# A two-layer trunk with its layer loop written out and its first loads reordered

### What does this kernel compute?

```python
DEPTH = 2; SEQ = 512; D_MODEL = 1024           # one core, float32
def reference(x, ...):                           # (1, 512, 1024)
    for l in range(DEPTH):
        x = x + mixer_block(rmsnorm(x, norm_mix[l]), w_in[l], b_forget[l], g_ret[l], g_sb[l], g_fox[l], w_out[l], pos)
        x = x + hier_moe(rmsnorm(x, norm_ffn[l]), w_group[l], b_group[l], w_router[l], b_router[l],
                         w_gate[l], w_up[l], w_down[l])
    return rmsnorm(x, norm_final)

def mixer_block(h, w_in, b_forget, ...):
    proj = h @ w_in                              # 1024 x 3461: q, k, v and gate of 6 retention heads,
                                                 # q, k, v of 5 stick-breaking and 5 forgetting heads
    o_ret = head_group_norm(retention(rotary(q), rotary(k), v), g_ret) * silu(gate)
    log_f = log_sigmoid(f_logit + b_forget)
    o_sb, o_fx = causal_block_mixers(...)        # then head_rms_norm with g_sb, g_fox
    return concat(o_ret, o_sb, o_fx) @ w_out

def hier_moe(h, ...):                            # top-1 of 4 groups, top-2 of its 8 experts
    hid = silu(xb @ w_gate[e]) * (xb @ w_up[e])  # 1024 x 512 each, 32 experts
    return gate-weighted sum of hid @ w_down[e]
```

### What does the change do?

Every engine's hardware loop over layers becomes a loop of the program that builds the kernel, so each layer has its own instructions and constant semaphore targets. The loops inside the experts stay. The copy `par` is gone: operations read `par_all[:, l]`. The staged constants and the six bias loads are issued behind the second weight piece of the first layer, the two loads of gains stay ahead of the weights, and VectorE builds its constant matrices after the first four weight splits.

```diff
-        par = sb("par", [P, N_PARAM])
...
-        g = {k: par[:, v] for k, v in PARAM.items()}
+        g = [{k: par_all[:, l, v] for k, v in PARAM.items()} for l in range(DEPTH)]
...
             sp.dma_start(cst[:, :], const[:, 0:N_CONST]).then_inc(const_loaded, 16)
-            sp.dma_start(work[:, 0:N_STAGED], const[:, N_CONST:]).then_inc(staged_loaded, 16)
             for l in range(DEPTH):
-                sp.dma_start(par_all[:, l, 0:4 * KD], gains[l, :, :]).then_inc(param_loaded, 16)
-                for name, src in (("b_forget", b_forget), ("b_group", b_group), ("b_router", b_router)):
-                    sp.dma_start(par_all[:, l, PARAM[name]], src[l, :].partition_broadcast(P)).then_inc(param_loaded, 16)
+                sp.dma_start(par_all[:, l, 0:4 * KD], gains[l, :, :]).then_inc(gains_loaded, 16)
+
+            def load_biases():
+
+                sp.dma_start(work[:, 0:N_STAGED], const[:, N_CONST:]).then_inc(staged_loaded, 16)
+                for l in range(DEPTH):
+                    for name, src in (("b_forget", b_forget), ("b_group", b_group), ("b_router", b_router)):
+                        sp.dma_start(par_all[:, l, PARAM[name]], src[l, :].partition_broadcast(P)).then_inc(param_loaded, 16)
...
-            with sp.Fori(0, DEPTH) as l:
+            for l in range(DEPTH):
...
                     if n == 1:
 
                         sp.wait_ge(combined, NT + l * NT)
+                        if l == 0:
+                            load_biases()
                         sp.dma_start(cos_sin[:, :], rope).then_inc(rope_loaded, 16)
...
-            with act.Fori(0, DEPTH) as l:
+            for l in range(DEPTH):
...
-                act.wait_ge(par_ready, l + 1)
+                if l == 0:
+                    act.wait_ge(gains_loaded, 16 * DEPTH)
...
             v.memset(zeros[:, :], 0.0).then_inc(zero_set, 1)
-            v.wait_ge(const_loaded, 16)
-            v.wait_ge(staged_loaded, 16)
-            v.tensor_copy(ident_b, c["ident"])
...
-            v.wait_ge(param_loaded, 16 * 4 * DEPTH)
+
+            def constant_mats():
+
+                v.wait_ge(const_loaded, 16)
+                v.wait_ge(staged_loaded, 16)
+                v.tensor_copy(ident_b, c["ident"])
...
+                v.wait_ge(param_loaded, 16 * 3 * DEPTH)
+
             for t in range(NT):
                 v.wait_ge(x_loaded[t], 16)
-            with v.Fori(0, DEPTH) as l:
+            for l in range(DEPTH):
                 base[0], count[0] = l * V_STEPS, 0
-                v.tensor_copy(par[:, :], par_all[:, bass.ds(l, 1), :].rearrange("p a n -> p (a n)")).then_inc(par_ready, 1)
-                v.wait_ge(par_ready, l + 1)
                 v.wait_ge(squared, l * 2 * NT + NT)
                 mean_rsqrt(l, 1, NT, D)
                 for t in range(NT):
                     normalise(t)
+                if l == 0:
+                    v.wait_ge(gains_loaded, 16 * DEPTH)
                 for t in range(NT):
                     turned(l, "h", "g_mix", t, out=x_rest)
...
                 for n in range(4):
                     rest_of_weights(l, n)
+                if l == 0:
+                    constant_mats()
```

More of the change, by code:

```diff
@@ L434, in trunk @@
         zero_set, zeros_written = sem("zero_set"), sem("zeros_written")
-        v_step, s_step, par_ready = sem("v_step"), sem("s_step"), sem("par_ready")
+        v_step, s_step, gains_loaded = sem("v_step"), sem("s_step"), sem("gains_loaded")
         squared, rms_ready, log_ready, nat_ready = sem("squared"), sem("rms_ready"), sem("log_ready"), sem("nat_ready")
@@ L638, in _ @@
             pool.wait_ge(zeros_written, 16)
-            with pool.Fori(0, DEPTH) as l:
+            for l in range(DEPTH):
                 b, fill, _, _ = JOBS["vs", NT - 1]
@@ L717, in turned @@
                     ins = act.activation(out[:, 4 + j, t * P:(t + 1) * P], bank[b][:, j * P:(j + 1) * P],
-                                         ACT.Copy, scale=g[gain][:, 4 + j:5 + j])
+                                         ACT.Copy, scale=g[l][gain][:, 4 + j:5 + j])
                 ins.then_inc(emptied[b], 1)
@@ L1175, in _ @@
             pe.wait_ge(const_loaded, 16)
-            with pe.Fori(0, DEPTH) as l:
+            for l in range(DEPTH):
                 for t in range(NT):
@@ L1393, in turned @@
                 tt(out[:, 0:4, t * P:(t + 1) * P], bank[b][:, :].rearrange("p (j n) -> p j n", j=4),
-                   g[gain][:, 0:4].unsqueeze(2).to_broadcast([P, 4, P]), ALU.mult).then_inc(emptied[b], 1)
+                   g[l][gain][:, 0:4].unsqueeze(2).to_broadcast([P, 4, P]), ALU.mult).then_inc(emptied[b], 1)
             def rotary(l, j):
@@ L1479, in forget_logits @@
                     b = wait_job(l, "vf", t)
-                    tt(logf[:, 0, t * N_FOX:(t + 1) * N_FOX], bank[b][:, 1 + W_FOX:1 + W_FOX + N_FOX], g["b_forget"],
+                    tt(logf[:, 0, t * N_FOX:(t + 1) * N_FOX], bank[b][:, 1 + W_FOX:1 + W_FOX + N_FOX], g[l]["b_forget"],
                        ALU.add).then_inc(emptied[b], 1)
@@ L1578, in route @@
                 b = wait_job(l, "route")
-                bias = par[:, PARAM["b_group"].start:PARAM["b_router"].stop]
+                bias = par_all[:, l, PARAM["b_group"].start:PARAM["b_router"].stop]
                 for t in range(NT):
@@ L1659, in mark_rows, with rows_picked @@
                 ins.then_inc(E.hot_ready, 1)
-            def rows_picked(E, n, width):
+            def rows_picked(E, l, n, width):
                 v.wait_ge(E.root_ready, n + 1)
@@ L1666, in rows_picked @@
                     v.wait_ge(E.picked, KD * n + k + 1)
-                    v.scalar_tensor_tensor(out=xt[:, k, 0:width], in0=chunk_bank(k, width), scalar=g["g_expert"][:, 2 * j + h:2 * j + h + 1],
+                    v.scalar_tensor_tensor(out=xt[:, k, 0:width], in0=chunk_bank(k, width), scalar=g[l]["g_expert"][:, 2 * j + h:2 * j + h + 1],
                                            in1=root_wide[:, 0:width], op0=ALU.mult, op1=ALU.mult).then_inc(E.xt_ready, 1)
@@ L1691, in _ @@
             v.memset(zeros[:, :], 0.0).then_inc(zero_set, 1)
-            v.wait_ge(const_loaded, 16)
-            v.wait_ge(staged_loaded, 16)
-            v.tensor_copy(ident_b, c["ident"])
[L1695 to L1701, removed]
-            v.wait_ge(param_loaded, 16 * 4 * DEPTH)
+            def constant_mats():
+                v.wait_ge(const_loaded, 16)
+                v.wait_ge(staged_loaded, 16)
+                v.tensor_copy(ident_b, c["ident"])
+                v.tensor_copy(strict_b, staged["strict_add"])
+                v.tensor_copy(causal_b, staged["causal_add"])
+                v.tensor_copy(neg_from_r, staged["neg_from"])
+                v.tensor_copy(neg_ones_r, staged["neg_ones"])
+                tt(pick_f[:, :], c["ident"][:, 0:N_FOX], c["ident"][:, 32:32 + N_FOX], ALU.add)
+                v.tensor_copy(count_mats[:, 0:P], staged["strict"])
+                v.tensor_copy(count_mats[:, P:2 * P], staged["neg_ones"])
+                v.wait_ge(param_loaded, 16 * 3 * DEPTH)
             for t in range(NT):
                 v.wait_ge(x_loaded[t], 16)
-            with v.Fori(0, DEPTH) as l:
+            for l in range(DEPTH):
                 base[0], count[0] = l * V_STEPS, 0
-                v.tensor_copy(par[:, :], par_all[:, bass.ds(l, 1), :].rearrange("p a n -> p (a n)")).then_inc(par_ready, 1)
-                v.wait_ge(par_ready, l + 1)
                 v.wait_ge(squared, l * 2 * NT + NT)
@@ L1805, in _ @@
                 rest_of_route()
-                rows_picked(main, l * N_BATCH, WIDE)
+                rows_picked(main, l, l * N_BATCH, WIDE)
                 mark_rows(main, l * N_BATCH + 1, WIDE, WIDE)
@@ L1820, in main_batch @@
                         if k == BATCH - 2 and pick:
-                            rows_picked(main, l * N_BATCH + n + 1, WIDE)
+                            rows_picked(main, l, l * N_BATCH + n + 1, WIDE)
                             if mark:
@@ L1838, in _ @@
                         mark_rows(over, n, CAP, CAP, l + 1)
-                        rows_picked(over, n, CAP)
+                        rows_picked(over, l, n, CAP)
                         gated(over, n)
```

### Where does the old version spend its time?

One profiled execution on the slowest core, in us unless ns is written; L12 is line 12 of the kernel. 1 busy time (PEld: TensorE's weight loads), 2 busy tenths in 40 slices (PEclk: granted clock), 3 DMA queues, 4 the chain that ended last, 5 costly groups with the idle time before them and its releaser, 6 DMA issues.

```text
span 1833.8 us, 26344 instructions
## 1 busy us (share of the span) xinstructions
PE 1575.4 (86%) x10048; PEld 1113.1 (61%) x10048; DVE 751.5 (41%) x1431; ACT 371.2 (20%) x811; POOL 105.2 (6%) x61
## 2 busy tenths in 40 slices
PE   4999988969998988988379999889599899889881
PEld 3888867756555545554168888668566455545540
DVE  3435476354333323322443454752643233223225
ACT  4232454410000000000142325444000000000001
POOL 0000050110000000000200003201000000000002
PEclk8999988979999999999779999899799999999996
DMA  7711101267999999999543111031599999999994
GB/s 260 165 58 47 47 1 50 89 275 301 421 422 421 422 421 422 421 421 422 192 166 114 36 47 47 1 138 71 239 378 423 422 421 422 422 422 422 421 376 161
DMA packets 100380, 477.97 MB, mean 261 GB/s; under 512 B 11360, under 2 KB 31840, under 8 KB 51104
## 3 DMA queue, kind: packets, MB, share of 16 engines
q1 hardware_dynamic: 86736, 447.11, 60.0%
q0 software_dynamic: 3280, 12.32, 2.6%
q10 hardware_dynamic: 10240, 16.79, 2.5%
HBM read 453.38 MB, written 22.81 MB: 260 GB/s over the span
## 4 chain that ended last, share of the span: by engine, by line
PE 66%; DMA 22%; DVE 5%; issue 3%; ACT 2%; SPq 1%; POOL 1%; POOLq 0%; ACTq 0%; DVEq 0%
PE bank L1020 22%; PE bank L1147 15%; DMA ring<-w_up 11%; PE bank L1170 8%; PE bank L1135 7%; DMA v_log<-w_gate 6%; PE bank L1076 4%; DMA ring<-w_gate 3%; PE bank L1062 2%; PE bank L1114 2%; PE bank L1089 1%; PE bank L1126 1%; PE bank L1156 1%; PE bank L1250 1%; DVE ring_r L1344 1%
## 5 line engine op out<-in xcount | busy, mean ns | idle before, releaser
L1147 PE MATMUL bank<-ring,work 128*64 128x256 f32 x3456 | 416.0, 396 | 67.6 <-DMA ring<-w_gate 46.5
L1147 PEld LDWEIGHTS bank<-ring,work 128*64 128x64 f32 x3456 | 251.0, 143 | 225.8 <-DMA ring<-w_gate 61.9
L1689 DVE COPY work<-bank 128x256 f32<-128x256 f32 x64 | 27.2, 425 | 494.5 <-PE bank L1156 494.5
L1020 PE MATMUL bank<-ring_r,trn_r 128*128 128x384 f32 (+3 forms) x768 | 205.5, 351 | 8.5 <-DVE v_log_r L1344 4.2
L1020 PE MATMUL bank<-trn_r,ring_r 128*128 128x512 f32 x512 | 172.4, 410 | 14.2 <-DVE ring_r L1344 14.1
L1020 PE MATMUL bank<-ring_r 128*128 128x512 f32 (+3 forms) x512 | 184.3, 360 | 0.0
L1020 PEld LDWEIGHTS bank<-ring_r,trn_r 128*128 128x128 f32 x768 | 138.4, 190 | 21.6 <-issue 11.3
L1344 DVE TENSOR_TENSOR ring_r<-ring,ring_r 128x1024 fp32r<-128x1024 f32 (+3 forms) x64 | 67.1, 1058 | 148.8 <-ACT ring_r L730 148.6
L1135 PE MATMUL bank<-work_r,nat_r 128*128 128x256 f32 x512 | 125.9, 287 | 0.0
L1020 PEld LDWEIGHTS bank<-trn_r,ring_r 128*128 128x128 f32 x512 | 98.7, 193 | 37.8 <-issue 17.0
L1675 DVE RECIPROCAL work<-work 128x256 f32<-128x256 f32 x64 | 112.2, 1753 | 2.2
(11 more groups left out here) (182 smaller groups left out, 1958.0 us busy)
## 6 DMA issues: line engine op xcount, KB each, us to landing
ring<-w_up SPq DMA_DIRECT2D x64, 2048.0 KB, 32.3
ring<-w_gate SPq DMA_DIRECT2D x44, 2048.0 KB, 27.6
region_qk<-w_down SPq DMA_DIRECT2D x22, 2048.0 KB, 23.0
ring<-w_down SPq DMA_DIRECT2D x22, 2048.0 KB, 24.6
v_log<-w_gate SPq DMA_DIRECT2D x20, 2048.0 KB, 26.9
trn<-w_down SPq DMA_DIRECT2D x20, 2048.0 KB, 24.0
ybuf<-x ACTq DMA_DIRECT2D x84, 128.0 KB, 7.2
ring<-w_out SPq DMA_DIRECT2D x4, 2048.0 KB, 7.7
```

The lines of the kernel that those rows point to most:

```text
L1020: ins = pe.matmul(dst, lhs, rhs, start=start and n == 0, stop=stop and n == 2)
L1147: ins = pe.matmul(dst[half * CAP:(half + 1) * CAP, 0:256], xt[:, k, column:column + CAP], w[:, h, j, half * 256:(half + 1) * 256], start=k ...
L1689: v.tensor_copy(hidt, bank[5][:, 0:256]).then_inc(E.hidt_ready, 1)
```

### What were the times without the change?

| item | value |
|---|---|
| median of three runs | 1833.22 us |
| the profiled execution's own time | 1835.6 us |
| its span | 1833.8 us |
| PE busy, granted clock | 1575.4 us (86%), 0.928 |
| DVE, ACT, POOL busy | 751.5, 371.2, 105.2 us |
| moved by DMA | 477.97 MB, mean 261 GB/s |
| chain that ended last | PE 66%, DMA 22%, DVE 5%, issue 3%, ACT 2% |

### What was predicted before the run?

The prediction took the chain to wait on the last parameter load at the start, and the expert stage to be bound by weight traffic. 1833.2 - 5.9 - 3.5 - 4.7 = 1819.1 us; predicted 1819 us, between 1811 and 1828 us.

### Did it help?

The kernel needs nearly the same time, 0.44% less.

The kernel after took 1825.76 us against 1834.64 us, medians of four runs each, a ratio of 0.9956 (95% interval 0.9939 to 0.9972): 8.9 us faster by the medians, 8.1 us by the ratio. In a second set of runs it took 1824.45 against 1835.29 us, ratio 0.995 (0.9931 to 0.9969): 10.8 us by the medians, 9.2 us by the ratio.

The account below looks back on a forecast made before the run.

Parts of the forecast that it names:

- The start: First layer's start: the mean no longer waits for the last parameter load, about 10.2 in place of 16.1 us, 5.9 us less.
- The jump back: Head of second layer: VectorE's 4.59 us idle is the hardware loop's jump and instruction refetch; written out, 3.5 us less.
- The constant targets: Mixers of both layers: a third of 7.0 us issue, registers computed for semaphore targets, goes in each, 4.7 us less.
- The way to a slower kernel: Second layer: doubled straight-line instructions stall at four points, 18.4 us, ending at 1837.5 us; chance of slower by over 0.2%: 0.03.

### Why was the prediction right, and where it was wrong?

**The main cause.** The kernel became 8.9 us faster (1825.76 against 1834.64 us, ratio 0.9956, interval 0.9939 to 0.9972) because two waits of VectorE left the chain: the one for the last parameter load at the start, and the one at its own jump back ahead of the second layer. Between the traces before and after, the stretches with these two waits are 5.83 and 2.97 us shorter, of 9.0 us in all. Each was measured by itself in the old kernel: with the new start alone it was 4.6 us faster (0.9975, 0.9965 to 0.9986), with VectorE's loop alone written out 3.9 us (0.9979, 0.9967 to 0.999). Together that is 8.5 us, against 8.1 and 9.2 us by the ratios of two sets of runs. The parts do not close, though: the third one, the four other loops written out with the old start, made the kernel 5 us slower by its ratio, which would leave 3.5 us in all. The gap of about 5 us is as wide as the intervals of these runs taken together, by an estimate, so whether the other loops cost less beside the new start stays open. The new start with VectorE's loop alone written out was not run.

The forecast was 1819 us, in a range of 1811 to 1828 us; the direction and the range held, and the likeliest time was 6.8 us too low.

**The start, forecast 5.9 us.** The step said that the mean of squares would move from 16.1 to about 10.2 us and all behind it with it. It moved to 10.20 us, and the first product from 31.59 to 25.76 us, 5.83 us. It holds: the wait hung on small loads that stood early in SyncE's order and that nothing needed yet. Behind them the next wait is for the last tile of `x`, and the first weights, now issued 4 us earlier, never became the next wait. A second trace of the kernel after has the first product at 25.34 us, and four kernels with the old start and other edits have it between 31.28 and 32.09 us. The timed worth of the start is less sure than this stretch: 4.6 us in the old loops, while the kernel after with the old start put back took 1834.58 against 1835.4 us (ratio 0.9999, 0.9982 to 1.0017), which would put it near 8 us.

**The jump back, forecast 3.5 us.** The step read 4.59 us of VectorE's idle time, with no releaser, as the jump of the hardware loop and the fetch behind it. With only VectorE's loop written out this idle time vanished and the mean came 1.38 us after the last sum in place of 4.96 us; with the four other loops written out and VectorE's kept it stayed, 4.61 us. So the wait is VectorE's own. The chain of the kernel before shows the jump itself, at the line of VectorE's loop, and the wait behind it (DVEq is VectorE's sequencer):

```profile
913.87 0.06 DVEq L1705
913.92 5.60 issue
919.53 0.08 DVEq L1705
```

The first 1.1 us of the wait pass behind the running last sum. In the window of the idle rest, 915.06 to 919.65 us, one packet of instructions moved, beside the next layer's weights (queue: packets, MB, share of the 16 DMA engines' time):

```profile
q14 instruction: 1, 0.01, 0.4%
```

All four traces in which VectorE keeps its loop have such a packet between the jump and the next instruction, and the four in which it is written out have no packet of instructions between the last sum and the mean. That supports the fetch behind the jump. The packet takes 0.3 us and starts 3.6 to 3.8 us after the jump, so most of the wait is not the transfer itself; what it is stays open. The Trainium skill says of this, in "Runtime: NRT & Kernel Launch", section "Instruction fetch mechanics", that "Branching breaks sequential prefetch": a taken branch to a page outside the window waits for its fetch. The trace agrees in kind, with 4.59 us of idle time and the packet in it. The bare branch is no explanation of such a size: "Advanced Engine Details and Errata", section "Control Flow Timing", of the Trainium skill gives about 51 ns for one that is always taken; the step at the loop's line took 0.06 us here. In the trace after, this stretch gained 2.97 us and not 3.6, as the stores of the last expert rows ahead of it took 0.8 us longer.

**The constant targets, forecast 4.7 us: this step failed.** It took "issue" in the chain (2.9% of 240 us in the first mixer) for register arithmetic and let a third of it go in each layer. The chain of the whole kernel did lose issue, from 3% to 2%, but a part of it was time in which work went on. The piece of 1.27 us that the step named lies at 246.53 us, inside two VectorE instructions that run from 246.47 to 250.90 us without a pause. Timeline of VectorE, kernel before, first layer:

```profile
246.47 4.43 DVE L1344 TENSOR_TENSOR ring_r<-ring,v_log_r 128x512 fp32r<-128x512 f32 x2
```

With VectorE's loop alone written out the mixers were no shorter (384.79 and 384.62 us against 384.11 and 384.51), so its own targets gave nothing. With the loops of PE, ACT, POOL and SP alone written out the kernel took 1837.83 against 1835.29 us (1.0027, 1.0009 to 1.0045), no gain but a small loss. The traces do show a part of the gain, in the mixers. In the four with these loops written out the first mixer takes 382.35 to 383.93 us, in the four that keep at least those of PE, POOL and SP 384.11 to 385.27 us. The second takes 382.52 and 383.72 us against 384.51 to 384.78 us; in the two others its granted clock was 0.94 in place of 0.92 or 0.93, and it took 380.04 and 380.28 us. At like clocks that is about 1.9 and 1.5 us by the means, 3.4 us in place of the 4.7 us, and whether it comes from the targets or from another part of the loops was not separated. With the four loops alone written out, the stretches behind the experts were 2.3 and 1.8 us longer and took all of it back. The sum had no term for that. Without the 4.7 us it gives 1823.8 us, 2 us under the measured time.

**What the forecast did not have.** Behind each layer's experts the first sum of rows started 3.5 to 4.5 us after the issue of the last two stores in all four traces with all loops but VectorE's, or all loops, written out, and 2.9 to 3.2 us in the four where PE, POOL and SP keep theirs. That is about 1 us at each layer end, on the chain. With ScalarE's loop alone written out it was 3.24 and 3.01 us, so the loop of the engine that issues the stores is not what brings it. The DMA queues do tell the two groups apart. The stores (q10) at the second layer's end, from the end of their issue to their landing, in the kernel before (1794.98 to 1797.35 us) and in the kernel after (1783.77 to 1787.16 us):

```profile
q10 hardware_dynamic: 160, 0.26, 48.6%
```

```profile
q10 hardware_dynamic: 160, 0.26, 33.9%
q8 instruction: 1, 0.02, 2.5%
```

The same 160 packets, and one packet of 16 KB of instructions among them. In all eight layer ends of the first group such a packet, of 0.9 to 1.6 us, moves while the stores do, and the last packet of the stores ends 3.1 to 3.9 us after their issue. In none of the eight of the second group does one move then, and it ends after 2.5 to 2.8 us. That the instructions hold the stores up is inferred from this; it was not tried by itself. Nor is it known whose instructions they are, nor why they come just then when PE, POOL and SP have no loop over the layers.

**The way to a slower kernel.** The forecast's strongest one, stalls of straight-line code worth 18.4 us, did not come in that size: at the head of the second layer VectorE's wait without a releaser is gone, and the mixer there is no longer than before (383.72 against 384.51 us). But with the old start the four other loops cost more written out than they bring, and the cost that the traces show there, about 1 us at each layer end, goes with a packet of instructions. So it pointed at the right part of the change.

### What carries over to other kernels?

When a hardware loop's jump lies on the chain, as idle time without a releaser on one engine between two layers, write out that engine's loop first and measure it alone; here, with the old start, VectorE's loop of the five carried the loops' gain and the other four gave none in the timed runs. Order the first loads by who needs them first, and split a wait on "all parameters" into the few that the first operation reads. "Issue" in a chain is worth its sum only where the timeline of the engine shows it idle there.

### What did the runs show of the hardware?

The first product's stretch ran at a granted clock of 0.50, the lower of the two levels (1.2 GHz), for 4.86 us before and for 3.13 us after, and then at 0.99 and 1.00, the upper one (2.4 GHz); what ran ahead of it was the same, transposes and then 7 us of an idle PE. Windows of the kernel before, and then of the kernel after (from:to, length, busy us of PE, PEld, DVE, ACT, POOL, granted clock, DMA share, GB/s):

```profile
31.59:36.45 4.86, 4.86 (x11) 3.81 (x12) 3.28 (x3) 1.27 (x2) 0.00 (x0) 0.50 1.01 359
36.45:50.58 14.13, 14.13 (x63) 11.73 (x62) 2.45 (x2) 3.11 (x4) 2.73 (x1) 0.99 0.60 109
```

```profile
25.76:28.89 3.13, 3.13 (x8) 2.46 (x8) 3.13 (x3) 1.29 (x2) 0.00 (x0) 0.50 0.92 252
28.89:43.82 14.93, 14.93 (x67) 12.39 (x66) 3.65 (x11) 3.09 (x4) 2.73 (x1) 1.00 0.61 206
```

So the first 72 products took 18.05 us in place of 18.98, and the lead grew from 5.83 to 6.76 us with no work changed. The Trainium skill describes in "TensorE: Matmul & The Clock Gate", section "What you observe", how the later ones of a run of matmuls are issued at almost twice the rate of the first; the trace agrees, with 0.50 and then 0.99 and 1.00. That the slow part differs by 1.7 us was not expected. It is not the new start's doing: over the eight traces these 72 products took 18.05 to 19.47 us, and 18.17 and 18.30 us in two with the old start. It sets how finely a single trace can be read.

A store's landing depended on how other engines' programs were written: with the same two instructions on ScalarE, 2.9 to 3.2 us from issue to the next sum in one form and 3.5 to 4.5 us in the other, and in the second form alone a packet of 16 KB of instructions moved among the stores' packets.

A jump back of VectorE's loop over the layers, from one layer's end to the next layer's head, left VectorE idle for 4.45 to 4.76 us in four traces, with a packet of 8 KB of instructions in that time.
